# The handover after each of three normed phases: next phase's first three units on one half of the tokens

### What does this kernel compute?

```python
for layer in range(DEPTH):
    hn = rms_norm(h, pre_mix_g[layer])
    ...
    h = h + rms_norm(mix, post_mix_g[layer])
    f = conv_ffn(rms_norm(h, pre_ffn_g[layer]), ffn_w_up[layer],
                 ffn_conv_w[layer], ffn_conv_b[layer], ffn_w_down[layer])
    h = h + rms_norm(f, post_ffn_g[layer])
return h
```

### Which lines change?

The order of the next phase's block 0 is changed. For its first three units (EARLY), the high products of tokens 0 to 127 run ahead (early_columns with half 0, which need w_hi alone), and those of tokens 128 to 255 with the w_lo products run later. The k-tiles are turned in eleven slots of two tiles: slots 0 to 2 are tiles 0 to 5 of the first half, slots 3 to 5 the same tiles of the second, slots 6 to 10 tiles 6 to 15 whole; they use banks 4 to 7 in place of one bank for each tile. Slots 0 and 1 are turned ahead of the last unit of the normed phase. The last block of a normed phase writes banks 2 and 7, post_gain moves by 8 KB, keep_busy leaves the three handovers, ScalarE and VectorE have a new order with the squares of h later, and the row scale goes to bank 7. The two-trip loops over pairs of a_out, down and b_out blocks are written out.

```diff
-    post_gain = place("post_gain", [P, D], F32, x_at)
+    post_gain = place("post_gain", [P, D], F32, x_at + 8 * KB)
...
-        def token_bank(ph, h_):
-
-
-            return 2 * h_ + (4 if ph is a_out else 0)
+        def token_bank(ph, h_, half):
+
+            if ph in NORMED and h_:
+                return (2, 7)[half]
+            return 2 * h_ + half + (4 if ph is a_out else 0)
...
+        EARLY = 3
+        SPLIT_TILES = UK * EARLY
+        SLOT_BANK = [4, 5, 6, 4, 5, 6, 7, 4, 5, 6, 7]
+        SLOT_BEFORE = {3: 0, 4: 1, 5: 2, 7: 3, 8: 4, 9: 5, 10: 6}
+        SLOTS = len(SLOT_BANK)
+
+        def slot_half(n):
+            return n // EARLY if n < 2 * EARLY else None
+
+        def slot_tiles(n):
+            first = UK * (n % EARLY if n < 2 * EARLY else n - EARLY)
+            return range(first, first + UK)
+
+        def slot_width(n):
+            return P if n < 2 * EARLY else T
+
+        def slot_place(n, j):
+            return ps[:, SLOT_BANK[n], j * slot_width(n):(j + 1) * slot_width(n)]
+
+        def slot_tokens(n):
+            half = slot_half(n)
+            return slice(0, T) if half is None else slice(half * P, (half + 1) * P)
+
+        def turned_base(t):
+            return KT + SLOTS * (t - 1)
+
+        def row_bank(t):
+            return 7 if t else 4
+
+        def x_base(t):
+            return 0 if t == 0 else KT + (KT + SPLIT_TILES) * (t - 1)
+
+        def x_whole(t, k):
+
+            return x_base(t) + k + 1 + (SPLIT_TILES if t else 0)
+
+        def x_slot(t, n):
+
+            return x_base(t) + UK * (n + 1)
...
+            def slot_high(t, slots):
+                for n in slots:
+                    act.wait_ge(x_turned, turned_base(t) + n + 1)
+                    for j, k in enumerate(slot_tiles(n)):
+                        c = PRE_GAIN[t] + k
+                        act.activation(x_parts[:, k, HI, slot_tokens(n)], slot_place(n, j), ACT.Copy,
+                                       scale=gains[:, c:c + 1]).then_inc(x_hi_ready, 1)
+
+            def slot_keep(t, slots):
                 if t == KV_NORM:
-
-                    for k in tiles:
-                        act.wait_ge(x_ready, KT * t + k + 1)
-                        act.copy(kv_raw[:, k, LO, :], turned(k)).then_inc(kv_kept, 1)
+                    for n in slots:
+                        act.wait_ge(x_ready, x_slot(t, n))
+                        first, w = slot_tiles(n)[0], slot_width(n)
+                        act.copy(kv_raw[:, first:first + UK, LO, slot_tokens(n)],
+                                 ps[:, SLOT_BANK[n], 0:UK * w].rearrange("p (k t) -> p k t", k=UK)).then_inc(kv_kept, 1)
...
             def turn_and_split(t, ph):
-
-
-                units(ph.first, RING - 1, RING)
-                for c in (0, 1, 2):
-                    x_high(t, range(c * TB, (c + 1) * TB))
-                    square_stream(t, c)
+                slot_keep(t, (0,))
+                units(ph.first, 2, 3)
+                slot_keep(t, (1,))
+                slot_high(t, (3, 4))
+                slot_keep(t, (2,))
+                units(ph.first, 3, RING)
+                slot_keep(t, (3,))
+                slot_high(t, (5, 6))
+                slot_keep(t, (4,))
                 units(ph.first, RING, RING + 1)
-                square_stream(t, NB - 1)
+                slot_keep(t, (5,))
+                slot_high(t, (7,))
+                slot_keep(t, (6,))
+                slot_high(t, (8,))
                 units(ph.first, RING + 1, RING + 2)
-                x_high(t, range((NB - 1) * TB, KT))
-                units(ph.first, RING + 2, ph.units)
+                slot_keep(t, (7,))
+                square_stream(t, 0)
+                slot_keep(t, (8,))
+                square_stream(t, 1)
+                units(ph.first, RING + 2, RING + 3)
+                square_stream(t, 2)
+                slot_high(t, (9, 10))
+                square_stream(t, 3)
+                slot_keep(t, (9,))
+                units(ph.first, RING + 3, ph.units)
+                slot_keep(t, (10,))
...
-                units(nxt.first, 0, RING - 1)
+                units(nxt.first, 0, 2)
+                slot_high(s + 1, (0, 1, 2))
                 square(s, LAST, (1,))
                 turn_and_split(s + 1, nxt)
...
             def turn_and_split(t, ph):
-
-
                 update_stream(t - 1, 0, 1)
                 units(ph.first, 1, 2)
-                x_low(t, range(0, TB))
+                slot_low(t, (3, 4))
                 update_stream(t - 1, 1, 1)
-                units(ph.first, 2, RING - 1)
-                x_low(t, range(TB, 2 * TB))
+                units(ph.first, 2, 3)
+                slot_low(t, (5,))
+                update_stream(t - 1, 2, 0)
                 update_stream(t - 1, 2, 1)
-                units(ph.first, RING - 1, RING)
+                slot_low(t, (6,))
+                units(ph.first, 3, RING)
+                update_stream(t - 1, 3, 0)
                 update_stream(t - 1, 3, 1)
-                x_low(t, range(2 * TB, 3 * TB))
+                slot_low(t, (7, 8))
                 units(ph.first, RING, RING + 2)
+                slot_low(t, (9, 10))
+                units(ph.first, RING + 2, RING + 3)
                 pre_means(t)
-                x_low(t, range(3 * TB, KT))
                 pre_diagonals(t)
-                units(ph.first, RING + 2, ph.units)
+                units(ph.first, RING + 3, ph.units)
...
+            def slot_low(t, slots):
+                for n in slots:
+                    dve.wait_ge(x_hi_ready, x_slot(t, n))
+                    for j, k in enumerate(slot_tiles(n)):
+                        at_tokens = slot_tokens(n)
+                        c = PRE_GAIN[t] + k
+                        dve.scalar_tensor_tensor(out=x_parts[:, k, LO, at_tokens], in0=slot_place(n, j),
+                                                 scalar=gains[:, c:c + 1],
+                                                 in1=x_parts[:, k, HI, at_tokens].bitcast(F32),
+                                                 op0=ALU.mult, op1=ALU.subtract).then_inc(x_ready, 1)
...
             def after_normed(s, nxt):
                 begin_post_norm(s)
                 post_norm(s, 0)
-                for c in range(NB):
-                    update_stream(s, c, 0)
+                update_stream(s, 0, 0)
+                update_stream(s, 1, 0)
                 units(nxt.first, 0, 1)
+                slot_low(s + 1, (0, 1, 2))
                 post_norm(s, 1)
                 turn_and_split(s + 1, nxt)
...
+            def early_columns(bank, u, src, half):
+
+                tokens = slice(half * P, (half + 1) * P)
+                for m in range(TB):
+                    to = ps[:, bank + m, :].rearrange("p (a t) -> p a t", a=2)
+                    for kk in range(UK):
+                        kt = UK * u + kk
+                        pe.matmul(to[:, :, tokens], w_hi[:, u, kk, m * P:(m + 1) * P], src[:, kt, :, tokens],
+                                  start=(kt == 0 and half == 0), stop=False, skip_group_check=True)
+                        if half == NH - 1:
+                            mm = pe.matmul(ps[:, bank + m, 0:T], w_lo[:, u, kk, m * P:(m + 1) * P],
+                                           src[:, kt, HI, :], start=False, stop=False, skip_group_check=True)
+                if half == NH - 1:
+                    mm.then_inc(unit_used, 1)
+
+            def first_columns(ph, t):
+
+
+                bank = column_bank(0)
+                pe.wait_ge(evacuated, ph.block0 - 1)
+                for u in range(EARLY):
+                    pe.wait_ge(unit_hi, ph.first + u + 1)
+                    pe.wait_ge(x_ready, x_slot(t, u))
+                    early_columns(bank, u, x_parts, 0)
+                turn_slots(t, (3, 4))
+                for u in range(EARLY):
+                    pe.wait_ge(unit_split, ph.first + u + 1)
+                    pe.wait_ge(x_ready, x_slot(t, EARLY + u))
+                    early_columns(bank, u, x_parts, 1)
+                    if u == 0:
+                        turn_slots(t, (5,))
+                        pe.wait_ge(evacuated, ph.block0)
+                        turn_slots(t, (6,))
+                    if u == 1:
+                        turn_slots(t, (7, 8))
+                for u in range(EARLY, ph.units):
+                    slot = u % RING
+                    pe.wait_ge(unit_split, ph.first + u + 1)
+                    for m in range(TB):
+                        for kk in range(UK):
+                            kt = UK * u + kk
+                            if m == 0:
+                                pe.wait_ge(x_ready, x_whole(t, kt))
+                            pe.matmul(ps[:, bank + m, :], w_hi[:, slot, kk, m * P:(m + 1) * P],
+                                      x_parts[:, kt, :, :].rearrange("p a t -> p (a t)"), start=False, stop=False,
+                                      skip_group_check=True)
```

(117 more changed lines are left out.)

29 lines of the change are left out of this document (12 added, 17 removed).

### What does the profiler show before the change?

One profiled execution on the slowest core, in us unless ns is written; L12 is line 12 of the kernel. 1 busy time (PEld: TensorE's weight loads), 2 busy tenths in 40 slices (PEclk: granted clock), 3 DMA queues, 4 the chain that ended last, 5 costly groups with the idle time before them and its releaser, 6 DMA issues.

```text
span 2168.1 us, 32276 instructions
## 1 busy us (share of the span) xinstructions
PE 2151.7 (99%) x11286; PEld 1836.7 (85%) x11286; DVE 1434.5 (66%) x1708; ACT 1015.3 (47%) x1158; POOL 43.9 (2%) x56
## 2 busy tenths in 40 slices
PE   8999999999999999999999999999999999999998
PEld 7888888888888888888888888888888888888887
DVE  5485567778787775444765575567787878774444
ACT  5444454444444444443654574454444444444442
POOL 1030000000000000000000000000000000000000
PEclk9999999999999999999999999999999999999999
DMA  8555545655565556555455544555655565565554
GB/s 274 183 178 169 194 159 191 193 188 190 182 195 191 187 196 210 191 182 201 164 186 184 184 146 164 187 165 193 192 185 187 192 193 185 179 223 194 193 192 152
DMA packets 208226, 406.09 MB, mean 187 GB/s; under 512 B 12496, under 2 KB 12608, under 8 KB 207520
## 3 DMA queue, kind: packets, MB, share of 16 engines
q1 hardware_dynamic: 206784, 398.51, 55.0%
q0 software_dynamic: 1248, 6.67, 0.9%
q10 hardware_dynamic: 128, 0.04, 0.0%
HBM read 403.06 MB, written 2.10 MB: 187 GB/s over the span
## 4 chain that ended last, share of the span: by engine, by line
PE 97%; DVE 1%; ACT 1%; issue 1%; DMA 0%; POOL 0%; DVEq 0%; POOLq 0%; ACTq 0%
PE ps L1182 38%; PE ps L1185 19%; PE ps L1198 13%; PE ps L1200 12%; PE ps L1199 12%; DVE w_lo L749 1%; PE ps L1253 0%; PE ps L1325 0%; PE ps L1394 0%; PE ps L1365 0%; PE ps L1260 0%; ACT w_hi L441 0%; ACT junk L478 0%; ACT x_parts L486 0%; PE ps L1376 0%
## 5 line engine op out<-in xcount | busy, mean ns | idle before, releaser
L749 DVE TENSOR_TENSOR w_lo<-raw,w_hi 128x1024 fp32r<-128x1024 f32 x752 | 923.4, 1234 | 674.0 <-ACT w_hi L441 669.1
L441 ACT CAST w_hi<-raw 128x1024 fp32r<-128x1024 f32 x752 | 784.1, 1049 | 967.5 <-PE ps L1185 539.1
L1182 PE MATMUL ps<-x_parts,w_hi 128*128 128x512 f32 x3328 | 1159.5, 395 | 2.2 <-DVE w_lo L749 1.6
L1185 PE MATMUL ps<-x_parts,w_lo 128*128 128x256 f32 x3328 | 923.9, 278 | 0.0
L1182 PEld LDWEIGHTS ps<-x_parts,w_hi 128*128 128x128 f32 x3328 | 624.2, 188 | 150.3 <-issue 3.3
L1185 PEld LDWEIGHTS ps<-x_parts,w_lo 128*128 128x128 f32 x3328 | 625.2, 188 | 0.0
L1198 PE MATMUL ps<-w_hi,g_parts 128*128 128x512 f32 x704 | 273.9, 389 | 0.0
L1200 PE MATMUL ps<-w_hi,g_parts 128*128 128x512 f32 x704 | 273.9, 389 | 0.0
L1199 PE MATMUL ps<-w_lo,g_parts 128*128 128x512 f32 x704 | 273.9, 389 | 0.0
L1198 PEld LDWEIGHTS ps<-w_hi,g_parts 128*128 128x128 f32 x704 | 132.1, 188 | 27.5
L1200 PEld LDWEIGHTS ps<-w_hi,g_parts 128*128 128x128 f32 x704 | 132.1, 188 | 27.4
(11 more groups left out here) (149 smaller groups left out, 1524.2 us busy)
## 6 DMA issues: line engine op xcount, KB each, us to landing
raw<-in_ffn_w_up SPq DMA_DIRECT2D x352, 512.0 KB, 3.5
raw<-in_ffn_w_down SPq DMA_DIRECT2D x176, 512.0 KB, 3.9
raw<-in_a_w_in SPq DMA_DIRECT2D x64, 512.0 KB, 4.4
raw<-in_a_w_out SPq DMA_DIRECT2D x32, 512.0 KB, 4.2
raw<-in_b_w_q SPq DMA_DIRECT2D x32, 512.0 KB, 3.5
raw<-in_w_k SPq DMA_DIRECT2D x32, 512.0 KB, 3.5
raw<-in_w_v SPq DMA_DIRECT2D x32, 512.0 KB, 4.0
raw<-in_b_w_o SPq DMA_DIRECT2D x32, 512.0 KB, 4.2
```

Source lines behind the costliest of these rows:

```text
L441: act.copy(w_hi[:, slot, :, :], raw[:, slot, :, :]).then_inc(unit_hi, 1)
L749: dve.tensor_tensor(w_lo[:, slot, :, :], raw[:, slot, :, :], w_hi[:, slot, :, :].bitcast(F32), ALU.subtract).then_inc(unit_split, 1)
L1182: pe.matmul(ps[:, bank + m, :], w_hi[:, slot, kk, m * P:(m + 1) * P], src[:, kt, :, :].rearrange("p a t -> p (a t)"), start=first, stop=False,
L1185: mm = pe.matmul(ps[:, bank + m, 0:T], w_lo[:, slot, kk, m * P:(m + 1) * P], src[:, kt, HI, :], start=False, stop=last, skip_group_check=True)
```

### How fast was the old version?

| | before |
|---|---|
| median of three runs | 2166.55 us (2165.82 to 2169.11) |
| profiled execution, its own time | 2170.29 us |
| span of the profiled execution | 2168.1 us |
| TensorE matmuls busy | 2151.7 us, 99% |
| VectorE busy | 1434.5 us, 66% |
| ScalarE busy | 1015.3 us, 47% |
| granted TensorE clock | 0.999 of full |
| mean DMA rate | 187 GB/s |

### What happened to the run time?

Run time stayed within half a per cent, down by 0.19%.

| | before | after |
|---|---|---|
| median, 20 runs each | 2168.34 us (2165.82 to 2178.90) | 2165.00 us (2163.70 to 2165.87) |
| ratio after to before | | 0.9981, 95% interval 0.9975 to 0.9988 |
| profiled execution, own time | 2170.29 us | 2163.70 us |
| its span | 2168.1 us | 2161.4 us |

The kernel became faster by 0.19% (0.12 to 0.25%). The medians lie 3.3 us apart; by the ratio it is 4.1 us, between 2.6 and 5.4. The runs of before do not lie around one value: ten of the 20 lie between 2165.8 and 2167.6 us, eight between 2169.1 and 2170.0, and two at 2176.2 and 2178.9, so its median falls into a gap where no run lies. The 20 of after all lie within 2.2 us. By means the distance is 4.0 us (2168.99 and 2165.02), of which 1.8 are the distance to the ten lower runs, 1.1 come from the eight in the middle and 1.1 from the two highest.

The account below looks back on a forecast made before the run. TensorE was taken as the bound, busy 99%. Per handover 3.75 - 0.3 - 0.8 - 0.4 = 2.25 us, 1.3 at q_in, sum 5.8 us off 2166.55, less the odd wait: 2161.0 us, 8 in 10 between 2156.5 and 2165.5.

Parts of the forecast that it names:

- The bound: Whole kernel: TensorE busy 99% of the span; only three handovers can win, 3.75 us of filler and waits each, 11.2 us.
- The price of splitting the products: At each handover: splitting 24 matmuls of 0.23 us into 48 of 0.12 adds about 0.3 us.
- The waits of the handover: At each handover: 0.8 us waiting on slot 3's turn, copy and subtraction, 0.4 us at slots 7 and 8.
- a lump for ScalarE's copies: At q_in, where ScalarE also keeps copies for K and V: gain taken as 1.3 us instead of 2.25.
- The way to the other side: At each handover VectorE and ScalarE fall 4 to 5 us behind, units await splits; near 2169 us; slower given 0.07.

Follow-up runs that it names:

- the second profile of before: The kernel before, run again with no edit and profiled; that execution's own time was 2167.92 us, with k_in in 88.4 us.

### Why was the prediction right in its range and where its sum was off?

The prediction was 2161.0 us from a base of 2166.55: 5.8 us off by the handovers alone, in a range of 2156.5 to 2165.5. The measured median is 2165.0, at the edge of the range. The gain is 3.3 us by the medians and 4.1 by the ratio, 0.19%, which lies just within the 0.2% to which the prediction gave 31 in 100; it had 62 in 100 for more.

**The measured gain has two causes.** First, the three handovers: TensorE now multiplies for tokens 0 to 127 where filler products ran. The stretches around them, which hold both the phase ahead and the phase behind, became 1.1 us shorter at a_out with up0, 0.8 to 1.6 at down0 with q_in and 1.0 at b_out with up1. Second, the pace of TensorE. In 39 of 80 runs the kernel before stood in a group with a median of 2169.74 us, 3.0 us above the group of 38 others (2166.75), and two profiles of it show why: the same 512 products of k_in took 90.1 us in one and 88.4 in the other with no wait in either, and q_in behind its first block went alike. The changed kernel (30 runs, median 2164.98) had no such run. In gate_u, too, the changed kernel has the better pace for half the phase, 0.8 us in every profile.

Against the better group of the kernel before, the changed kernel is 1.8 us faster. The profiles of like pace in q_in and k_in show more, 4.0 us between their own times: 2.9 in the three handover stretches, 0.8 in gate_u, 0.6 in the first DMAs, less 0.3 us behind the start of down1 (the last phase). The profiled execution of the kernel before took 1.2 us more than its group's median there, and that of the changed kernel took 1.0 less than its own. Where the executions without a profile differ from these is not known, so how the 1.8 us divide stays open.

**The bound was right.** TensorE was at 99%, and 4.6 us lay between the last product of a normed phase and the first of the next, of which 3.75 could be won. After the change that stretch holds early products and no filler; the step from 4.86 us between the two products to 0.38 us is seen in the trace.

**The price of splitting the products was right.** It was put at 0.3 us a place; by spacing, 72 products of 0.12 us against 24 pairs of 0.232 and 0.115 us make 0.31.

**The waits of the handover were sized too small, and this is where the sum failed.** The prediction had 0.8 us for slot 3 and 0.4 us for slots 7 and 8, together 1.2 us. The trace has 1.23 us for slot 3 (the first two tiles of tokens 128 to 255), 0.43 for slots 7 and 8, and 0.31 us that the prediction left out, for the cast of unit 2, which stands on ScalarE behind the square of the last block: 2.0 us of listed waits. By how late the products and transposes start, against the spacing without a wait, it is more: 1.4, 0.6 and 0.5 us, together 2.5. 3.75 - 0.3 - 2.5 leaves 1.0 us, and 1.0 to 1.1 was measured at the two up phases against 2.25 predicted. Turning slots 3 and 4 half a unit sooner took 0.47 us off the wait but only 0.2 us off each of the two up phases, since the turn then waited for h itself: the way from the last product over the norm of the second half, turn, cast and subtraction takes 5.5 us, and the early products with the last turn fill 3.5.

**At q_in the prediction had 1.3 us of gain by a lump for ScalarE's copies; the handover itself gave near nothing there.** TensorE waited 1.0 us for the split of unit 6, where the kernel before waited 0.4, since VectorE stood idle 3.45 us for ScalarE's cast of slots 9 and 10. The wait for the cast of unit 2 was also longer, 0.6 us. The stretch of down0 with q_in is 0.8 us shorter than in the second profile of before, but there TensorE started block 1 of q_in 0.76 us late, behind the copy of the row scale; in the changed kernel it is not late there.

**The pace was not in the prediction at all.** Its sum of 5.8 us was too large for the handovers: 2.9 us by the profiles of like pace, 1.8 by the medians against the better group. That the measured median still lay in the range was in part luck. The base of three runs had its median in the better group, and the changed kernel has no second group. Had it had one in half of its runs, as the kernel before, its median would have stood near 2166.5 us, an estimate from 2165.0 and half of 3.0, and outside the range. The wait of 1.0 us at q_in seems to matter for the pace: with the cast of slots 9 and 10 moved ahead of a square the wait was gone, one execution was as short as 2163.4 us, but seven of ten stood near 2167, for a median of 2166.9 against 2165.0.

**The way to the other side, VectorE and ScalarE 4 to 5 us behind with the weight splits, did not come about.** Beyond the waits named, ScalarE and VectorE kept up: up0 and up1 go at 2.77 us a unit from unit 8 on.

What decides the pace stays open. A pause is not enough: with the row scale copied twice in the kernel before both groups stayed (four and five of ten), and with a wait of 2.7 us put into q_in two of ten were still 3 us above the rest. In the kernel before the profiles part where block 1 begins and needs the row scale: where its first product came 0.03 or 0.27 us late the units behind took 2.83 us, where it came 0.76 or 1.04 us late, or not late at all, they took 2.77. Four late starts make no rule, and no run was built to test it. The Trainium skill's page "TensorE: Matmul & The Clock Gate" says, in the section "Architectural detail: the array is 16× 32×32, not 1× 128×128", that TensorE's queue can pull weight loads ahead of running products. The trace agrees: in k_in of the kernel before the load for the product of 1180.20 us starts at 1180.09, together with the product ahead of its own (1180.08). Whether the two paces are two ways in which this queue settles, no run here shows.

### What carries over to other kernels?

When filler at a handover is replaced by work, follow the chain that the filler covered down to the first product that needs it (norm, turn, cast, subtraction, and the casts that stand in ScalarE's order ahead of it), since early work is worth only what fits before that chain ends: here 1.0 us of 3.75. Look at the single runs of both kernels before a difference of 0.2% is explained: the kernel before had half of its runs in groups 3 us and more above the rest, and its distance to the changed kernel was 3.3 us by the medians of one comparison and 1.8 by those of another. Two profiles of the same program, one of each group, show where the groups part.

### What did the hardware show that was not expected?

- The same stream of alternating products of 512 and 256 columns ran at 2.77 or 2.83 us for 16 of them, with the granted clock at 0.999 in both, and kept its pace for up to 167 units; the long stretches at 2.83 in q_in with k_in and in up1 began with a product that started late. In one execution of the kernel with the row scale copied twice, up1 alone took 9.0 us more behind a start 0.03 us late.
- Adding work can hide in this: the kernel before with a wait of 2.7 us put into q_in had a median only 0.6 us higher than the kernel before beside it (2170.26 and 2169.64 us).
- That one wait of 2.7 us was followed by 3.2 us at half the granted clock, which cost another 1.5 us.
- With a wait of 1.0 us of TensorE's taken away, the median was 1.9 us higher (2166.89 and 2164.98 us).
